# Narrow weight blocks of a fused projection: plain fp32 products replaced by three rounded products, in one ring with the wide blocks

## The edit

All 40 narrow blocks use the three fp32r products, on the last 144 or 148 columns of hH and hL. Every chunk of every block is split by ScalarE and GpSimd; wH and wL become rings of four, and ScalarE rounds three pieces ahead. `own`, its summing on GpSimd and its scaling on VectorE are gone; the inverse root is applied when VectorE (formerly ScalarE) takes a narrow result out of PSUM. The blocks are put in an order of one wide block and two narrow ones throughout, and their chunks are interleaved: one wide chunk, then two narrow chunks. PSUM banks are dealt out anew, and the indexer's units, the selection steps and the gates move to new positions of the list.

```diff
-    order = [("keys", 0, C_KI), ("kv", 0, C_K)]
-    order += [("index", j, C_QI + j * P) for j in range(8)]
-    order += [("kv", j, C_K + j * P) for j in range(1, 4)]
+    order = [("keys", 0, C_KI)]
+    for j in range(2 * KV):
+        order += [("kv", j, C_K + j * P), ("index", 2 * j, C_QI + 2 * j * P), ("index", 2 * j + 1, C_QI + (2 * j + 1) * P)]
...
-        own = sbt("own", [P, KT, OWNX])
-        RAW = 6
-        wH = [sbt(f"wH{i}", [P, CK, P], F32R) for i in range(2)]
-        wL = [sbt(f"wL{i}", [P, CK, P], F32R) for i in range(2)]
+        RAW, PARTS, AHEAD = 6, 4, 3
+        wH = [sbt(f"wH{i}", [P, CK, P], F32R) for i in range(PARTS)]
+        wL = [sbt(f"wL{i}", [P, CK, P], F32R) for i in range(PARTS)]
...
-        narrow_bank, rel_bank = bank[3:5], bank[5:8]
+        square_bank, narrow_bank, rel_bank = bank[5:8], (bank[5], bank[7]), (bank[3], bank[4], bank[6])
...
-        pieces = []
-        for s, (kind, j, _) in enumerate(BLOCKS):
-            pieces += [("wide", s, c) for c in range(NCH)] if s in WIDE else [("narrow", s, 0)]
+        pieces = [("wide", 0, c) for c in range(NCH)]
+        for s in WIDE[1:]:
+            beside = [("narrow", n, c) for n in (s + 1, s + 2) for c in range(NCH)]
+            for c in range(NCH):
+                pieces += [("wide", s, c)] + beside[2 * c:2 * c + 2]
...
-        UNITS_AT = 6
+        UNITS_AT, UNIT_PIECES = 4, 12
...
-                        old, oc = divmod(n - RAW, NCH)
-                        if old in WIDE:
-                            sp.wait_ge(low_ready, wide_of(old) * NCH + oc + 1)
-                        else:
-                            sp.wait_ge(narrow_steps, narrow_of(old) * NCH + oc + 1)
+                        sp.wait_ge(low_ready, n - RAW + 1)
...
+                def low_part(n):
+
+                    pool.wait_ge(high_ready, n + 1)
+                    pool.tensor_tensor(wL[n % PARTS][:, :, :], raw[slot(n)][:, :, :], wH[n % PARTS][:, :, :].bitcast(F32), ALU.subtract).then_inc(low_ready, 1)
...
+                def high_part(n):
                     act.wait_ge(raw_loaded[slot(n)], 16 * (n // RAW + 1))
+                    if n >= PARTS:
+
+                        act.wait_ge(piece_steps, steps_after[n - PARTS])
+                    nc.scalar.activation(wH[n % PARTS][:, :, :], raw[slot(n)][:, :, :], ACT.Copy).then_inc(high_ready, 1)
...
+                    if NCH <= i + AHEAD < len(pieces):
+                        high_part(i + AHEAD)
...
-                def narrow_block(s):
-                    kind = BLOCKS[s][0]
-                    o = narrow_of(s)
-                    back, width = (0, OWNX) if kind == "own_conv" else (BACK, OWN)
-                    if o < 2:
-                        pe.wait_ge(evacuated, 4 + o)
-                    else:
-                        pe.wait_ge(narrow_out, o - 1)
-                    for c in range(NCH):
-                        n = s * NCH + c
-                        if o == 0:
-                            pe.wait_ge(own_ready, c + 1)
-                        pe.wait_ge(raw_loaded[slot(n)], 16 * (n // RAW + 1))
-                        for k in range(CK):
-                            kk = c * CK + k
-                            last = pe.matmul(narrow_bank[o % 2][:, 0:width], raw[slot(n)][:, k, :], own[:, kk, back:], start=kk == 0, stop=kk == KT - 1)
-                        last.then_inc(narrow_steps, 1)
+                def narrow_chunk(s, c):
+
+                    o, n = narrow_of(s), piece_of[s, c]
+                    low, high = wL[n % PARTS], wH[n % PARTS]
+                    a = TOK - (OWNX if BLOCKS[s][0] == "own_conv" else OWN)
+                    into = narrow_bank[o % 2][:, 0:TOK - a]
+                    if c == 0:
+                        if o < 2:
+                            pe.wait_ge(meaned, 1)
+                        else:
+                            pe.wait_ge(narrow_out, o - 1)
+                    pe.wait_ge(low_ready, n + 1)
+                    for k in range(CK):
+                        kk = c * CK + k
+                        pe.matmul(into, low[:, k, :], hH[:, kk, a:], start=kk == 0, stop=False)
+                        pe.matmul(into, high[:, k, :], hL[:, kk, a:], start=False, stop=False)
+                        last = pe.matmul(into, high[:, k, :], hH[:, kk, a:], start=False, stop=kk == KT - 1)
+                    last.then_inc(piece_steps, 1)
...
+                def narrow_evacuate(s):
+                    kind, j, _ = BLOCKS[s]
+                    o, n = narrow_of(s), stored_number(s)
+                    of = narrow_bank[o % 2]
+                    dve.wait_ge(piece_steps, steps_after[piece_of[s, NCH - 1]])
+                    if kind == "index":
+                        V.tensor_tensor(qi[:, j, :], of[:, 0:OWN], inv_rms[:, OWN_FROM:], ALU.mult).then_inc(narrow_out, 1)
+                        return
```

More of the change, by code:

```diff
@@ L219, in project_window @@
         FIRST_CHUNKS = (0, 1, 6, 10)
-        pieces = []
-        for s, (kind, j, _) in enumerate(BLOCKS):
-            pieces += [("wide", s, c) for c in range(NCH)] if s in WIDE else [("narrow", s, 0)]
+        pieces = [("wide", 0, c) for c in range(NCH)]
[3 more added lines that the diff above has]
+                pieces += [("wide", s, c)] + beside[2 * c:2 * c + 2]
+        assert len(pieces) == NCH * len(BLOCKS)
+        piece_of = {(s, c): i for i, (_, s, c) in enumerate(pieces)}
+        steps_after = np.cumsum([3 if kind == "wide" and c == NCH - 1 else 1 for kind, _, c in pieces]).tolist()
         units = []
@@ L227, in project_window, with wide_number @@
             units += [("sample", hd, 0) for hd in (2 * m, 2 * m + 1)]
-        UNITS_AT = 6
-        index_from = [i for i, p in enumerate(pieces) if p[0] == "wide" and p[1] == WIDE[2]][0]
-        EACH = 1
+        UNITS_AT, UNIT_PIECES = 4, 12
         SELECTIONS = -(-SAMPLE_TOP // 8) + -(-PROMPT_TOP // 8) + 3
-        gates_from = index_from + 28 + -(-SELECTIONS // EACH)
+        def wide_number(i):
+            kind, s, c = pieces[i]
+            return WIDE.index(s) * NCH + c if kind == "wide" else -1
+        index_from = FIRST_CONV * NCH
+        selects_from = piece_of[WIDE[FIRST_CONV + UNIT_PIECES // NCH], 0]
+        select_pieces = [i for i in range(selects_from, len(pieces)) if (i - selects_from) % 12 in ((2, 3, 4, 5, 7) if pieces[i][1] < WIDE[FIRST_CONV + H] else (2, 3, 4, 5, 7, 8))][:SELECTIONS]
+        gates_from = (FIRST_CONV + 13) * NCH
         GATES_LOAD, GATES_TURN, GATES_BEGIN, GATES_ACT, GATES_LOG, GATES_SUM, GATES_SPLIT, GATES_EXP, GATES_ROWS = (gates_from + n for n in (0, 4, 5, 6, 7, 8, 9, 10, 11))
         def units_of(i):
-            m = i - index_from
-            return range(m * UNITS_AT, (m + 1) * UNITS_AT) if 0 <= m < 8 else ()
+            m = wide_number(i) - index_from
+            return range(m * UNITS_AT, (m + 1) * UNITS_AT) if 0 <= m < UNIT_PIECES else ()
         def gate_tiles(n):
@@ L268, in load_chunk @@
                 def load_chunk(n):
-                    s, c = divmod(n, NCH)
+                    _, s, c = pieces[n]
                     if n == EARLY:
@@ L302, in load_keys @@
                         sp.dma_start(kiT[rows, SEQ + PAST:SEQ + LS], scratch["wide"][0, 0:ID, SEQ:TOK]).then_inc(keys_loaded, 16)
-                for s, (kind, j, _) in enumerate(BLOCKS):
-                    for c in range(NCH):
-                        if s * NCH + c >= EARLY:
-                            load_chunk(s * NCH + c)
-                    if s == 4:
+                for n in range(EARLY, len(pieces)):
+                    load_chunk(n)
+                    if n == piece_of[WIDE[2], NCH - 1]:
                         load_keys()
-                    if s == pieces[GATES_LOAD][1]:
+                    if wide_number(n) == GATES_LOAD:
                         sp.wait_ge(gates_cleared, 1)
@@ L337, in _ @@
             def _(pool):
[L338 to L351, removed]
+                def low_part(n):
+                    pool.wait_ge(high_ready, n + 1)
+                    pool.tensor_tensor(wL[n % PARTS][:, :, :], raw[slot(n)][:, :, :], wH[n % PARTS][:, :, :].bitcast(F32), ALU.subtract).then_inc(low_ready, 1)
+                for n in range(len(pieces)):
+                    if wide_number(n) == GATES_LOAD - 4:
                         pool.wait_ge(masks_ready, 2)
                         pool.memset(abT[:, TOK:], 0.0).then_inc(gates_cleared, 1)
-                    low_part(m)
+                    low_part(n)
             @block.scalar
             def _(act):
-                def high_part(m):
-                    s, c = WIDE[m // NCH], m % NCH
-                    n = s * NCH + c
+                def high_part(n):
                     act.wait_ge(raw_loaded[slot(n)], 16 * (n // RAW + 1))
-                    if m >= 2:
-                        act.wait_ge(wide_steps, steps_when_used(m - 2))
-                    nc.scalar.activation(wH[m % 2][:, :, :], raw[slot(n)][:, :, :], ACT.Copy).then_inc(high_ready, 1)
```

(120 more changed lines are left out.)

35 lines of the change are left out of this document (14 added, 21 removed).

## The program it belongs to

```python
h = _rmsnorm(x, norm_w)                      # x is (B, T, 2048), all fp32
q_a, k_a, v_a, z_a, q_i, k_i, w_i, qkv_b, z_b, a_b, b_b = _split_proj(h @ w_in)
...
conv_out, new_conv = _causal_conv(qkv_b, conv_state, conv_w)
```

## Baseline

| | before |
|---|---|
| runs, median (lowest to highest) | 1231.15 us (1227.54 to 1240.04) |
| profiled execution, span of its slowest core | 1240.9 us |
| spans of the eight cores | 1207.7 to 1240.9 us |
| TensorE busy | 1068.2 us (86%), 7503 matmul records |
| TensorE weight loads busy | 986.5 us (80%) |
| VectorE, ScalarE, GpSimd busy | 508.4, 306.1, 310.5 us |
| mean granted TensorE clock of that core | 0.952 |

### One profiled run, no edit

How to read it: one execution, slowest core, us unless ns; L and a number is a source line. 1 busy time by engine, 2 the same in 40 slices (tenths; PEclk the granted TensorE clock), 3 DMA queues, 4 the chain that set the end, 5 groups by cost and what they waited for, 6 DMA issues and landing times. The chain is left out here.

```text
span 1240.9 us, 18873 instructions; the slowest of 8 cores (1207.7 to 1240.9 us)
## 1 busy us (share of the span) xinstructions
PE 1068.2 (86%) x7503; PEld 986.5 (80%) x7503; DVE 508.4 (41%) x980; ACT 306.1 (25%) x760; POOL 310.5 (25%) x453
## 2 busy tenths in 40 slices
PE   5988999999899999989998997466788778787967
PEld 4787777989899999989998997355677667677867
DVE  4730245156767771212222222153555565542312
ACT  5610233101111111111310111334443454320101
POOL 3410111211111111111111111127456445640012
PEclk9998999999999999999999999678999999989989
DMA  7748311344534343444444343812022111135471
GB/s 199 180 115 212 89 45 38 98 100 119 125 114 115 107 105 99 121 123 127 117 112 116 118 124 97 251 58 70 8 65 64 28 54 56 28 82 156 115 276 39
DMA packets 86955, 132.28 MB, mean 107 GB/s; under 512 B 28700, under 2 KB 41540, under 8 KB 86740
## 3 DMA queue, kind: packets, MB, share of 16 engines
q1 hardware_dynamic: 78580, 117.16, 34.6%
q10 hardware_dynamic: 8288, 13.91, 3.4%
HBM read 113.34 MB, written 17.70 MB: 106 GB/s over the span
## 5 line engine op out<-in xcount | busy, mean ns | idle before, releaser
L519 PE MATMUL bank<-hH,wL 128*128 128x344 f32 (+1 forms) x960 | 314.4, 328 | 28.2 <-POOL wL L342 28.2
L520 PE MATMUL bank<-hL,wH 128*128 128x344 f32 (+1 forms) x960 | 312.5, 326 | 0.0
L521 PE MATMUL bank<-hH,wH 128*128 128x344 f32 (+1 forms) x960 | 310.4, 323 | 0.0
L342 POOL TENSOR_TENSOR wL<-region,wH 128x512 fp32r<-128x512 f32 x84 | 110.2, 1313 | 592.2 <-ACT wH L366 591.9
L519 PEld LDWEIGHTS bank<-hH,wL 128*128 128x128 f32 x960 | 183.8, 191 | 36.1 <-POOL wL L342 32.4
L520 PEld LDWEIGHTS bank<-hL,wH 128*128 128x128 f32 x960 | 183.8, 191 | 0.1
L521 PEld LDWEIGHTS bank<-hH,wH 128*128 128x128 f32 x960 | 183.6, 191 | 0.0
L542 PE MATMUL bank<-own,region 128*128 128x144 f32 (+1 forms) x1280 | 168.6, 292 | 12.0 <-DMA region<-in_w_in 11.1
L542 PEld LDWEIGHTS bank<-own,region 128*128 128x128 f32 x1280 | 164.4, 194 | 15.0 <-DMA region<-in_w_in 8.1
L653 DVE TENSOR_TENSOR region<-bank,inv_rms 128x344 f32<-128x344 f32 (+1 forms) x47 | 24.0, 518 | 318.5 <-PE bank L521 304.4
L366 ACT ACTIVATE wH<-region 128x512 fp32r<-128x512 f32 x84 | 52.7, 629 | 273.5 <-PE bank L521 191.8
(11 more groups left out here) (276 smaller groups left out, 1647.8 us busy)
## 6 DMA issues: line engine op xcount, KB each, us to landing
region<-in_w_in SPq DMA_DIRECT2D x244, 256.0 KB, 4.3
wide_scratch<-region ACTq DMA_DIRECT2D x16, 521.5 KB, 3.9
region<-in_x_T SPq DMA_DIRECT2D x16, 520.0 KB, 6.1
shared_yv<-in_w_out SPq DMA_DIRECT2D x10, 512.0 KB, 5.6
shared_yk<-in_w_out SPq DMA_DIRECT2D x10, 512.0 KB, 4.9
shared_decays<-sums_scratch SPq DMA_DIRECT2D x8, 576.0 KB, 4.3
shared_yk<-wide_scratch SPq DMA_DIRECT2D x8, 521.5 KB, 4.3
shared_yv<-wide_scratch SPq DMA_DIRECT2D x8, 521.5 KB, 4.8
```

The lines of the kernel that those rows point to most:

```text
L342: pool.tensor_tensor(wL[m % 2][:, :, :], raw[slot(s * NCH + c)][:, :, :], wH[m % 2][:, :, :].bitcast(F32), ALU.subtract).then_inc(low_read ...
L519: pe.matmul(o, wL[m % 2][:, k, :], hH[:, kk, a:b], start=first, stop=False)
L520: pe.matmul(o, wH[m % 2][:, k, :], hL[:, kk, a:b], start=False, stop=False)
L521: last = pe.matmul(o, wH[m % 2][:, k, :], hH[:, kk, a:b], start=False, stop=end)
```

## Measured

New time over old: 1.0096, so slower.

| | before | after |
|---|---|---|
| runs, median | 1234.56 us | 1246.03 us |
| ratio, 95% interval | | 1.0096 (1.006 to 1.0132) |
| span of the profiled execution | 1240.9 us | 1244.5 us |
| spans of the eight cores | 1207.7 to 1240.9 us | 1222.3 to 1244.5 us |
| TensorE busy | 1068.2 us | 1115.4 us |

The medians of the other five are 1233.66 and 1245.68 us: the kernel became slower by 0.6 to 1.3%, some 12 us.

The account below looks back on a forecast made before the run. The prediction took TensorE to bound the kernel in the projection; +4 us for the narrow products and -25 us of idle time made -21 us, 1231 - 21 = 1210 us, range 1165 to 1270 us.

Parts of the forecast that it names:

- TensorE bounds the kernel where the change acts: Projection: TensorE busy for 150.9 and 150.0 of 160 us at clock 0.98; VectorE, ScalarE and GpSimd have room.
- The weight load's own pace should bind the narrow products too: Narrow blocks: the load of 128 fresh weight columns, read as 90 ns, sets the pace of the fp32r products.
- Four records take 360 ns, 90 ns apiece, so 1920 x 90 = 173 us: Narrow blocks: pace taken from four records of 72 columns with 128 weight columns each, giving 173 us for 1920 fp32r records.
- They now take 168.6 us, 132 ns for each record: The 40 narrow blocks before the change: 1280 records at 132 ns, 168.6 us.
- the term of the products: Narrow products: 173 us after the change against 168.6 us before, so they bring nothing: +4 us.
- About 25 of 40 us of idle time come back: TensorE's waits, 28.2 us for low parts and 12.0 us for raw weights: rings, lead and interleaving return about 25 us.
- GpSimd keeps up: Splitting: GpSimd gets 160 more subtractions, one per chunk, and keeps up at three chunks in some 8 us.
- The sum, 4 - 25 = -21 us: Whole kernel: +4 us of products less 25 us of idle time, 1231 - 21 = 1210 us.
- The milder form of the counter-case: Narrow products slowed toward plain fp32's pace: 120 ns each, 1268 us; full form 1544 us; slower by over 1%: 0.29.

## Review

### Why the prediction was wrong

The main cause of the measured outcome: three rounded products of a narrow tile need three loads of 128 fp32r weight columns, and each load takes 112 ns, longer than 144 columns stream. The narrow products went from 159 us (1280 plain fp32 records, 124 ns apart) to 215 us (1920 records of 112 ns), 56 us more. Some 51 us of that came back within the projection, 34.5 us of them as filled gaps and an estimated 7 to 13 us by a higher clock. With the new order and rings kept and one plain fp32 product put in place of the three (the small products left out), the kernel took 1193.8 us against 1246.0 us; with 64 weight columns in place of 128 the steps fell from 112 to 68 ns and the kernel took 1179.5 us; with 72 or 232 moving columns in place of 144 the steps stayed at 112 and 111 ns (1252.8 and 1251.2 us). With one load shared by two of the three products, and all three still computed, the kernel took 1200.7 us.

- "TensorE bounds the kernel where the change acts": right. After the change it is busy for 670 of 670 us there, and the three changes that made its narrow products cheaper (plain fp32, 64 weight columns, one load for two products) brought the end forward by 52, 67 and 45 us.
- "The weight load's own pace should bind the narrow products too": the mechanism was right. The Trainium skill, page "TensorE: Matmul & The Clock Gate", section "LDWEIGHTS (loading the stationary operand)", puts the load at the number of weight columns divided by 1.2, in ns, an estimate of 107 ns for 128 columns and 53 ns for 64. The traces agree within 5% for 128 columns, 111 to 112 ns; with 64 the load no longer shows, since 68 ns is what 144 columns take to stream (70 ns in the first step of a burst of after).
- "Four records take 360 ns, 90 ns apiece, so 1920 x 90 = 173 us": this step failed. The four records, of two plain fp32 products, stood behind a wide product. With 72 columns in nearly all narrow products, the runs showed what the start of such a burst is made of: 30 ns for the first step, and 110, 110, 110 for the next, 360 ns in all. The 80 ns that the first step lacks are paid behind the burst, and the trace of before had them too:

```profile
621.28 0.41 PE L519 MATMUL bank<-hH,wL 128*128 128x352 f32 x1
621.52 0.32 PE L520 MATMUL bank<-hL,wH 128*128 128x352 f32 x1
```

The wide product behind the four records is followed after 240 ns in place of 160, so the burst that started at 620.92 costs 440 ns, 110 apiece. Dividing 360 by four put the load at 90 ns; the steady pace is 112. That is (112 - 90) x 1920, 42 of the missing us.
- "They now take 168.6 us, 132 ns for each record": mis-sized. The busy time of the group holds the end of each burst, which overlaps the product behind it, and stretches at the lower clock. Within a burst the records stand 124 ns apart, 159 us. That is another 10 us. Together the term of the products was forecast at +4 and is +56 us.
- "About 25 of 40 us of idle time come back": right in kind and too small. 34.5 us of idle time are gone from each core in the mean, and the clock rose from 0.98 or 0.99 to 1.00. With rings of two and one piece of lead in the same order the kernel took 1412.7 us, so the order by itself doesn't keep TensorE fed; rings and lead without the new order were not run.
- "GpSimd keeps up": right. Its busy time grew from 310.5 to 516.5 us and TensorE waited 1.3 us for it.
- The sum, 4 - 25 = -21 us, was to be some +56 - 51 = +5 us for the projection, and 3.8 us more behind it. The milder form of the counter-case, 120 ns a product and 1268 us, was nearer than the forecast of 1210 us, though its reason (an fp32r product of few columns slowed to the pace of plain fp32) is not what the runs showed. The range of 1165 to 1270 us held the result by its width; the sum had the other sign.

### What to carry to other kernels

An fp32r product costs the larger of its stream and its weight load: here 112 ns for 128 weight columns, whatever the moving width from 72 to 232 columns, against 156 ns for 344. Where the moving operand of a split product is narrow, count the loads, and let products that share weights share one load: joining hH and hL beside each other turned a kernel 1% slower than before into one 2.5% faster (1.8 to 3.1%). Take a pace from a long run of equal instructions, start to start, and not from a short burst behind other work: its first step is short, and what it lacks stands behind its last record.

### What the runs showed of the hardware that was not expected

The share of time that the weight loads are busy doesn't tell when they bind. In the kernel before, from 240 to 400 us, loads are busy for 149.6 of TensorE's 150.9 us, although wide products of 344 columns follow each other at 156 ns, more than the 112 ns of a load; one load is drawn with some 190 ns while loads follow each other at 112. The Trainium skill, page "Perfetto Trace Analysis", section "Identifying the Most-Contended Engine", names the loads' busy share, beside the share of the peak rate that the products reach, as a measure of how near TensorE is to its roof. Here the loads' busy time from 80 to 750 us rose only from 602.4 to 646.0 of 670 us, and it was the distance from start to start that told streaming and loading apart.

VectorE's convolution steps became a third longer, 1741 against 1306 ns in the mean for the same 128x1043 operation, with the same operands. The traces show where: three of them in before, then three in after beside GpSimd's subtractions.

```profile
394.72 3.99 DVE L703 SCALAR_TENSOR_TENSOR region<-region,cw 128x1043 f32<-128x1043 f32 x3
```

```profile
361.09 4.08 POOL L339 TENSOR_TENSOR wL<-region,wH 128x512 fp32r<-128x512 f32 x2
361.81 5.81 DVE L672 SCALAR_TENSOR_TENSOR region<-region,cw 128x1043 f32<-128x1043 f32 x3
```

Over the eight cores of before all 384 steps took 1305 to 1310 ns, and no GpSimd instruction ran beside any of them. In after 191 of 384 took 2202 to 2227 ns, each with a GpSimd instruction beside it for at least 1095 ns; the other 193 took 1305 to 1310 ns, 185 of them with none beside it and 8 with one for up to 0.58 us. So a step that met a subtraction for long took 0.9 us more. GpSimd's busy time from 80 to 750 us rose threefold, from 98.0 to 310.9 us on the slowest core of each, but its amount alone doesn't decide: with the plain products, where GpSimd did as many subtractions, the mean was 1535 ns. No run took the subtractions away with the rest unchanged. TensorE never waited for VectorE in the projection of after, so it cost nothing here.
